# Order of the expert passes, two state fetches and three output tiles in a two-layer backbone step

## What was changed

Pass 0 is now followed by the passes with two blocks, then by those with one block, and the last. The slots of the tokens in the scratch tensor, the table of experts by pass and the addresses of fetches and stores follow from that order, and `pool_pick` stands between the same two loops, so that it now runs after the passes with two blocks. The first two states `CN` are fetched ahead of the wait for the rows and their transfers. In the output projection's first unit, the third tile of tokens comes ahead of the second.

```diff
@@ pe_mixer1
             n_tile(pe, U_OUTC, 0, Hh[:, 0, :], Hl[:, 0, :], True, False)
-            pe.wait_ge(rd_done, NM)
-            n_tile(pe, U_OUTC, 1, Hh[:, 0, :], Hl[:, 0, :], True, False)
             pe.wait_ge(ht_made, HM - 1)
             pe.wait_ge(modc_read, cols_before(LATE[1] - 1))
-            n_tile(pe, U_OUTC, 2, Hh[:, 0, :], Hl[:, 0, :], True, False).then_inc(unit_used, 1)
+            n_tile(pe, U_OUTC, 2, Hh[:, 0, :], Hl[:, 0, :], True, False)
+            pe.wait_ge(rd_done, NM)
+            n_tile(pe, U_OUTC, 1, Hh[:, 0, :], Hl[:, 0, :], True, False).then_inc(unit_used, 1)
@@ pool_mixer1
             pool.wait_ge(nat_copied, 1)
+            for u in range(2):
+                h, d, r = unit(u)
+                pool.dma_start(CN[:, d, 0:128], a["state_C"][0, 0, d, h]).then_inc(cn_in[d], 16)
             pool.wait_ge(row_out, 64)
...
                 if u >= 2:
                     pool.wait_ge(num_made, u - 1)
-                pool.dma_start(CN[:, d, 0:128], a["state_C"][0, 0, d, h]).then_inc(cn_in[d], 16)
+                    pool.dma_start(CN[:, d, 0:128], a["state_C"][0, 0, d, h]).then_inc(cn_in[d], 16)
@@ pool_table (slots of the tokens)
-            pool.tensor_scalar(over, cs, 128.0, -128.0, ALU.mult, ALU.add)
-            ch.step(pool.tensor_scalar(near, cd, 256.0, None, ALU.mult))
+            pool.tensor_scalar(over, cs, 128.0, None, ALU.mult)
+            pool.tensor_scalar(over2[:, 7:8], cd[:, 7:8], 256.0, 128.0, ALU.mult, ALU.add)
+            pool.tensor_tensor(far, cs, sgl, ALU.subtract)
+            ch.step(pool.tensor_scalar(near, cd, 256.0, -128.0, ALU.mult, ALU.add))
...
-            ch.step(pool.tensor_scalar(far, far, 128.0, 128.0, ALU.mult, ALU.add))
+            ch.step(pool.tensor_scalar(far, far, 128.0, None, ALU.mult))
+            ch.step(pool.tensor_tensor(far, far, over2[:, 7:8].to_broadcast([128, NE]), ALU.add))
...
@@ pe_experts (act_experts and dve_experts likewise)
             pe_pass(pe, 0, 0, False, (0, 1))
-            first, twins = passes(pe)
-            with pe.Fori(1, first) as p:
-                pe_pass(pe, p, 0, False, (0,))
-            with pe.Fori(1, twins + 1) as q:
-                pe_pass(pe, q + first - 1, q, True, (0, 1))
-            pe_pass(pe, first + twins, 0, False, (), twins, final=True)
+            n2, n = passes(pe)
+            with pe.Fori(1, n2 + 1) as p:
+                pe_pass(pe, p, p, True, (0, 1))
+            with pe.Fori(n2 + 1, n) as p:
+                pe_pass(pe, p, 0, False, (0,), n2)
+            pe_pass(pe, n, 0, False, (), n2, final=True)
@@ pool_experts
             pool_norm(pool, ch, 2)
             pool_norm_load(pool, 3)
-            with pool.Fori(1, first) as p:
-                fetch(0, p + 1, p * 128 + 128)
-                store(0, p + 1, p * 128)
+            with pool.Fori(1, n2 + 1) as p:
+                fetch(0, p + 1, p * 256 + 128)
+                fetch(1, p, p * 256 + 256)
+                store(0, p + 1, p * 256 - 128)
+                store(1, p, p * 256)
                 stored(0, p + 1)
+                stored(1, p)
             pool_pick(pool, ch)
-            with pool.Fori(1, twins + 1) as q:
-                at = nc.s_assert_within(q * 256 + first * 128 - 256, 128, 128 * (NBMAX + 1) - 512)
-                fetch(0, q + first, at + 256)
-                fetch(1, q, at + 384)
-                store(0, q + first, at)
-                store(1, q, at + 128)
-                stored(0, q + first)
-                stored(1, q)
-            n = first + twins
+            with pool.Fori(n2 + 1, n) as p:
+                fetch(0, p + 1, n2 * 128 + p * 128 + 128)
+                store(0, p + 1, n2 * 128 + p * 128)
+                stored(0, p + 1)
```

More of the change, by code:

```diff
@@ L1955, in pool_table @@
             pool.tensor_scalar(cap, dbl, 192.0, None, ALU.mult)
-            pool.tensor_scalar(over, cs, 128.0, -128.0, ALU.mult, ALU.add)
-            ch.step(pool.tensor_scalar(near, cd, 256.0, None, ALU.mult))
+            pool.tensor_scalar(over, cs, 128.0, None, ALU.mult)
+            pool.tensor_scalar(over2[:, 7:8], cd[:, 7:8], 256.0, 128.0, ALU.mult, ALU.add)
+            pool.tensor_tensor(far, cs, sgl, ALU.subtract)
+            ch.step(pool.tensor_scalar(near, cd, 256.0, -128.0, ALU.mult, ALU.add))
             pool.memset(cap[:, 0:1], 128.0)
             pool.memset(cap[:, 7:8], 128.0)
-            pool.tensor_tensor(far, cs, sgl, ALU.subtract)
-            ch.step(pool.tensor_tensor(near, near, over[:, 7:8].to_broadcast([128, NE]), ALU.add))
-            pool.tensor_scalar(near[:, 7:8], near[:, 7:8], 256.0, None, ALU.add)
+            pool.tensor_tensor(near[:, 7:8], over2[:, 7:8], over[:, 7:8], ALU.add)
             pool.memset(near[:, 0:1], 0.0)
-            ch.step(pool.tensor_scalar(far, far, 128.0, 128.0, ALU.mult, ALU.add))
+            ch.step(pool.tensor_scalar(far, far, 128.0, None, ALU.mult))
+            ch.step(pool.tensor_tensor(far, far, over2[:, 7:8].to_broadcast([128, NE]), ALU.add))
             ch.step(pool.tensor_tensor(far, far, cap, ALU.subtract))
@@ L1985, in pool_counts @@
             k16 = C("iota16", 1).unsqueeze(2).to_broadcast([1, 16, NE])
[L1986 to L1989, removed]
+            pool.tensor_copy(ctl_f[0:1, 0:1], cd[0:1, 7:8])
+            pool.tensor_scalar(ctl_f[0:1, 1:2], cs[0:1, 7:8], cd[0:1, 7:8], 1.0, ALU.add, ALU.add)
+            ch.step(pool.tensor_scalar(mark[0:1, :], cs[0:1, :], cd[0:1, 7:8], None, ALU.add))
+            pool.tensor_tensor(eid[:, :, 0:NE], k16, cd[0:1, :].unsqueeze(1).to_broadcast([1, 16, NE]), ALU.subtract)
             ch.step(pool.tensor_tensor(eid[:, :, NE:2 * NE], k16, mark[0:1, :].unsqueeze(1).to_broadcast([1, 16, NE]),
@@ L2029, in passes @@
             eng.wait_ge(route_step, 7)
-            first = eng.value_load(ctl[0:1, 0:1], min_val=2, max_val=11)
-            twins = eng.value_load(ctl[0:1, 1:2], min_val=1, max_val=5)
-            return first, twins
+            n2 = eng.value_load(ctl[0:1, 0:1], min_val=1, max_val=5)
+            n = eng.value_load(ctl[0:1, 1:2], min_val=3, max_val=12)
+            return n2, n
         def turns(p, q):
@@ L2065, in sp_experts @@
                     sp.dma_start(dst, src).then_inc(moe_full[v % MRING], 16)
-            first, twins = passes(sp)
-            with sp.Fori(0, first + twins) as j:
+            n2, n = passes(sp)
+            with sp.Fori(0, n) as j:
                 e = sp.value_load(ctl[0:1, bass.ds(j + 2, 1)], min_val=0, max_val=NE - 1)
@@ L2182, in act_experts @@
             act_pass(act, 0, 0, False, (0, 1))
-            first, twins = passes(act)
-            with act.Fori(1, first) as p:
+            n2, n = passes(act)
+            with act.Fori(1, n2 + 1) as p:
+                act_pass(act, p, p, True, (0, 1))
+            with act.Fori(n2 + 1, n) as p:
                 act_pass(act, p, 0, False, (0,))
-            with act.Fori(1, twins + 1) as q:
-                act_pass(act, q + first - 1, q, True, (0, 1))
-            act_pass(act, first + twins, 0, False, (), last=True)
+            act_pass(act, n, 0, False, (), last=True)
         def dve_pass(dve, p, q_, twin, nxt, last=False, ch=None):
@@ L2275, in dve_experts @@
             dve_pass(dve, 0, 0, False, (0, 1))
-            first, twins = passes(dve)
-            with dve.Fori(1, first) as p:
+            n2, n = passes(dve)
+            with dve.Fori(1, n2 + 1) as p:
+                dve_pass(dve, p, p, True, (0, 1))
+            with dve.Fori(n2 + 1, n) as p:
                 dve_pass(dve, p, 0, False, (0,))
-            with dve.Fori(1, twins + 1) as q:
-                dve_pass(dve, q + first - 1, q, True, (0, 1))
-            dve_pass(dve, first + twins, 0, False, (), True, ch)
+            dve_pass(dve, n, 0, False, (), True, ch)
         def pe_pass(pe, p, q_, twin, nxt, twins=None, final=False):
@@ L2400, in pool_experts @@
             pool_counts(pool, ch)
-            first, twins = passes(pool)
+            n2, n = passes(pool)
             pool.wait_ge(scattered, 96)
@@ L2405, in pool_experts @@
             pool.dma_start(hsn[0], tok[128:256, :]).then_inc(tok_in[0], 16)
-            pool.dma_start(hsn[1], tok[bass.ds(first * 128 + 128, 128), :]).then_inc(tok_in[1], 16)
+            pool.dma_start(hsn[1], tok[256:384, :]).then_inc(tok_in[1], 16)
             pool.sem_inc(yb_free[1], 1)
@@ L2452, in pool_experts @@
             pool.sem_inc(pool_pass, 1)
-            pool.wait_ge(tok_turned[1], twins + 1)
+            pool.wait_ge(tok_turned[1], n2 + 1)
             pool.sem_inc(pool_pass, 1)
```

## The computation

```python
g = g.transpose(2, 0, 3, 1); ig = g[0::2]; lf = jax.nn.log_sigmoid(g[1::2])
h_f, Cf, nf, mf = _mlstm_chunkwise(q, k, v, ig[0], lf[0], C0[:, 0], n0[:, 0], m0[:, 0])
h_b, Cb, nb, mb = _mlstm_chunkwise(flip(q), flip(k), flip(v), flip(ig[1]), flip(lf[1]), C0[:, 1], n0[:, 1], m0[:, 1])
hs = h_f + flip(h_b)
hn = (hs - mu) * lax.rsqrt(var + LN_EPS) * head_g
out = (jax.nn.sigmoid(o) * hn) @ w_out
x = _post_norm(x, out, gate, g, b, alpha)
# experts: D_FF_EXPERT = 1792
top_val, top_idx = lax.top_k(h @ router_w + router_b, 2)
top_w = jax.nn.softmax(top_val, axis=-1)
for e in range(8):
    gate, up = jnp.split(h @ w_gu[e], 2, axis=-1)
    y = y + combine[..., e:e + 1] * ((jax.nn.silu(gate) * up) @ w_down[e])
```

## Baseline

| | |
|---|---|
| time, median of 3 runs (lowest to highest) | 1445.26 us (1443.14 to 1448.24) |
| the profiled execution's own time | 1446.22 us |
| its span | 1444.6 us |
| TensorE (PE) busy | 1357.8 us, 94% |
| VectorE (DVE) busy | 942.7 us, 65% |
| ScalarE (ACT) busy | 771.7 us, 53% |
| GpSimd (POOL) busy | 205.9 us, 14% |
| moved by DMA | 362.98 MB, mean 251 GB/s |
| granted TensorE clock, mean | 0.988 |

### Its profile

One profiled execution on the slowest core, in us unless ns is written; L12 is line 12 of the kernel. 1 busy time (PEld: TensorE's weight loads), 2 busy tenths in 40 slices (PEclk: granted clock), 3 DMA queues, 4 the chain that ended last, 5 costly groups with the idle time before them and its releaser, 6 DMA issues.

```text
span 1444.6 us, 21261 instructions
## 1 busy us (share of the span) xinstructions
PE 1357.8 (94%) x6883; PEld 1113.2 (77%) x6883; DVE 942.7 (65%) x1234; ACT 771.7 (53%) x1172; POOL 205.9 (14%) x282
## 2 busy tenths in 40 slices
PE   6999889999999989998879899799999999999996
PEld 2766468999999979986557687688888888788784
DVE  0425557363333475323886799999999999866797
ACT  1423555233233353332434687588888888755683
POOL 0010000080000002303330463200000000040020
PEclk9999999999999999999999999899999999999998
DMA  9786664459444524436656599999999999997691
GB/s 329 236 287 238 213 223 120 138 193 367 123 123 130 143 62 132 123 125 236 241 210 207 190 373 366 371 371 367 371 368 372 368 366 371 366 367 222 227 359 58
DMA packets 271285, 362.98 MB, mean 251 GB/s; under 512 B 17006, under 2 KB 225164, under 8 KB 271084
## 3 DMA queue, kind: packets, MB, share of 16 engines
q1 hardware_dynamic: 258602, 321.58, 67.4%
q0 software_dynamic: 12368, 40.44, 7.5%
q10 hardware_dynamic: 242, 0.01, 0.0%
HBM read 340.15 MB, written 20.76 MB: 250 GB/s over the span
## 4 chain that ended last, share of the span: by engine, by line
PE 76%; DVE 9%; issue 4%; ACT 4%; DMA 4%; SPq 3%; POOL 0%; DVEq 0%; ACTq 0%
PE PS L2326 22%; PE PS L508 14%; PE PS L2334 10%; PE PS L484 7%; PE PS L485 7%; PE PS L486 7%; PE PS L633 2%; SPq L2072 2%; DMA raw<-in_moe_w_gu 1%; DVE wlo L2093 1%; ACT whi L2089 1%; DMA BIG<-in_poolm 1%; DMA raw<-in_ada_w 1%; PE PS L2294 1%; PE PS L658 1%
## 5 line engine op out<-in xcount | busy, mean ns | idle before, releaser
L460 DVE TENSOR_TENSOR wlo<-raw,whi 128x1024 fp32r<-128x1024 f32 x130 | 168.1, 1319 | 225.9 <-ACT whi L457 225.6
L2093 DVE TENSOR_TENSOR wlo<-BIG,whi 128x1024 fp32r<-128x1024 f32 x216 | 267.5, 1256 | 38.8 <-ACT whi L2089 34.4
L2089 ACT ACTIVATE whi<-BIG 128x1024 fp32r<-128x1024 f32 x216 | 227.7, 1059 | 51.7 <-PE PS L2326 21.7
L2326 PE MATMUL PS<-whi,Hh 128*128 128x512 f32 x560 | 223.8, 400 | 1.7 <-DVE wlo L2093 1.2
L2093 DVE TENSOR_TENSOR wlo<-raw,whi 128x1024 fp32r<-128x1024 f32 x162 | 202.7, 1264 | 30.9 <-ACT whi L2089 28.0
L2326 PE MATMUL PS<-wlo,Hh 128*128 128x512 f32 x560 | 218.3, 390 | 0.0
L484 PE MATMUL PS<-Hh,whi 128*128 128x384 f32 (+1 forms) x624 | 209.0, 335 | 4.0 <-DVE Hl L797 2.2
L486 PE MATMUL PS<-Hh,wlo 128*128 128x384 f32 (+1 forms) x624 | 207.6, 333 | 0.0
L485 PE MATMUL PS<-Hl,whi 128*128 128x384 f32 (+1 forms) x624 | 207.4, 332 | 0.0
L2326 PE MATMUL PS<-whi,Hl 128*128 128x512 f32 x504 | 197.2, 391 | 0.0
L2089 ACT ACTIVATE whi<-raw 128x1024 fp32r<-128x1024 f32 x162 | 171.2, 1059 | 42.0 <-PE PS L2334 20.1
(11 more groups left out here) (409 smaller groups left out, 1932.7 us busy)
## 6 DMA issues: line engine op xcount, KB each, us to landing
raw<-in_moe_w_gu SPq DMA_DIRECT2D x252, 256.0 KB, 7.0
BIG<-in_moe_w_gu SPq DMA_DIRECT2D x252, 256.0 KB, 6.9
raw<-in_ada_w SPq DMA_DIRECT2D x96, 512.0 KB, 5.2
BIG<-in_moe_w_down SPq DMA_DIRECT2D x90, 512.0 KB, 8.4
raw<-in_ffn_w_gu SPq DMA_DIRECT2D x44, 512.0 KB, 4.8
raw<-in_moe_w_down SPq DMA_DIRECT2D x36, 512.0 KB, 8.0
raw<-in_w_in_c SPq DMA_DIRECT2D x32, 512.0 KB, 4.1
scr_tok<-BIG POOLq DMA_DIRECT2D x27, 512.0 KB, 10.7
```

What stands on the lines that cost most here:

```text
L460: self.eng.tensor_tensor(wlo[:, s, :], raw[:, s, :], whi[:, s, :].bitcast(f32), ALU.subtract).then_inc(lo_made, 1)
L2089: act.activation(whi[:, slot(v), :], moe_raw(v), ACT.Copy).then_inc(hi_made, 1)
L2093: dve.tensor_tensor(wlo[:, slot(v), :], moe_raw(v), whi[:, slot(v), :].bitcast(f32), ALU.subtract).then_inc(lo_made, 1)
L2326: last = pe.matmul(PS[:, 6 * b + c % 2, :], lhs, wt[:, s, 512 * k:512 * k + 512], start=(q == 0 and k == 0 and i == 0), stop=(q == 3 and k ...
```

## Measured

Run time stayed within half a per cent, down by 0.43%.

The changed kernel takes 1437.26 us (median of 6 runs, 1435.51 to 1439.39) beside 1445.37 us for the kernel before (6 runs, 1443.14 to 1448.24). These two medians lie 8.1 us apart; the ratio that the text goes by, 0.9957 with an interval of 0.9945 to 0.997, is not their quotient and means 6.2 us less (4.3 to 8.0). In the later runs the kernel before had medians of 1442.82 and 1443.2 us, 5.6 and 5.9 us above the changed kernel. The profiled execution took 1438.94 us, its span 1437.3 us. In the kernel after, the products are L2330 and L2338 (before: L2326 and L2334), ScalarE's copies L2093 and VectorE's splits L2097 (before: L2089 and L2093), and the copy that ends a pass of experts L2153 (before: L2149).

A forecast was written before the change was run, and what follows sets the result against it. The prediction took the expert passes as bound by TensorE, with nothing to spare in a pass with one block. Its terms, -8 - 1.5 + 1.5 - 1.4 - 0.5, gave about -10 us: 1435 us, between 1429 and 1443.

The forecast's parts named there:

- The stall behind pass 0: Behind pass 0, beside GpSimd's normalisation: the pass with two blocks put there absorbs most of TensorE's lag, saving 8 of 10.6 us.
- slots filled early: Expert passes: the DMA fills its fourteen slots early, so later passes with one block idle less, 1.5 us saved.
- The picking: Picking arithmetic (17.31 us of GpSimd) moves into a pass with one block, where VectorE is busy longer: 1.5 us added.
- The earlier state fetch: In the mixer, fetching the first states earlier was put at 0.5 us saved.
- The output tiles: In the output projection, the third output tile fills a wait of 1.6 us: 1.4 us saved.

## Afterwards

### Why the forecast time was met though several of its steps missed

The main cause: the expert passes of the kernel before (pass 0, then passes 1 to 7, of which six have one block of tokens and one has two, then the last pass) had two limits of about 10 us each, hidden behind one another: GpSimd's normalisation, which holds up VectorE (it splits the weights for TensorE) behind pass 0, and the loads of weights. The new order lifts both in passes 1 to 7, but gives most of that back in the last pass, where the loads come too late. With the order of the expert passes alone changed, the kernel took 1441.67 us, 2.5 us less than before (ratio 0.9983, 0.9973 to 0.9994): 9.1 us less in passes 1 to 7, 6.7 us more in the last pass. The rest of the 6.2 us that the whole change saved (ratio 0.9957, 0.9945 to 0.997) is put down to the mixer and its output tiles, as the only other edits.

- *The stall behind pass 0 would mostly be absorbed by the pass with two blocks: 8 of 10.6 us.* This held in the trace: TensorE idles 1.8 us beside the normalisation at full clock, where it had idled 8.6 us and then run at 0.56. The stalled pass took 73.4 us where its like take 60.7, and the pass with two blocks takes 105.8 us beside the normalisation where it took 103.7 beside the picking: 10.6 of 12.7 us were absorbed, and 9.0 with the order alone. The pace was put at 0.65 of a pass with one block; 60.7 and 103.7 us for as many units give 0.59. But the stall was not the price by itself. With the normalisation alone moved away, the stall went and the time did not change (ratio 1.0005, 0.9993 to 1.0017): ScalarE then waited 32.1 us for loads in 280 us, instead of 4.4. With both the normalisation moved and 8% less to load, the kernel before took 1430.84 us (ratio 0.9916), with 11.2 us less in passes 1 to 7. The new order needs both of its effects for its gain: the pass with two blocks gives VectorE time and also lets the loads run ahead.
- *The stage was said to be bound by TensorE, with the loads as a side term: slots filled early, 1.5 us saved.* This step failed. The 1.5 us did not come: a pass with one block takes 60.7 us before and after. And these passes use weights a little faster than 368 GB/s bring them: 60.7 us with loads in stock, 62.5 us without (the kernel before with the normalisation moved away), so the fourteen slots of loaded weights are a stock that drains. Before, the pass with two blocks lay just ahead of the last pass and filled them up for the end. Now six passes with one block follow it; the queue of the loads last waits for a free slot in the second of them, and in the last pass TensorE issues 14, 8 and 14 instructions in 5 us where 23 are usual: 8.7 us lost in the profiled execution. That this is the loads is shown by the changed kernel with 8% less to load: its last pass took 81.9 us, about the 82.2 us of the kernel before, instead of 90.9 us. The forecast had no term for it. In the last pass the loads also share the DMA with GpSimd's transfers, 3.15 MB from 1347 to 1400 us where the whole pass before it had 1.05 MB; how much of the 8.7 us these take is not shown.
- *The picking (GpSimd's `pool_pick`) would cost 1.5 us in a pass with one block.* Little of this is seen: beside it TensorE was busy 49.56 us of 50 with 228 instructions, the same as without it, and the pass took 61.1 us where the next took 60.7. VectorE's splits of the weights, which took 3.1 to 3.4 us beside the normalisation, stayed at 1.21 to 1.47 us.
- *The earlier state fetch: 0.5 us.* The mechanism was not priced from its own wait. TensorE waited 2.5 to 2.8 us for the first state, and in the kernel before the granted clock was 0.60 to 0.72 in the 5 us behind that wait; with the fetch alone moved, the second unit's numerator (the product of its weights with the values and the state) came 2.3 to 2.8 us sooner and the kernel took 1442.32 us beside 1443.2 us (ratio 0.999, 0.998 to 1.0). How much of the 2.8 us reaches the end is open within 0 to 2.9 us, so the time does not tell whether 0.5 us was too small.
- *The output tiles: 1.4 us.* From VectorE's last row of the mixer (757.40 us before, 753.11 us after) to the transposes behind the output projection (790.48 and 785.36 us) it took 33.1 us before and 32.25 us after, so 0.8 us, and the term was too large; with the order of the expert passes alone, or the state fetch alone, it was 33.1 us. The tiles are thus told apart by the trace, not by a run of their own.

So the sum forecast -10 us and the change brought -6.2 us. Larger savings than forecast ahead of the expert passes and in passes 1 to 7 (in the profiled executions 5.1 us, of which 1.2 us were there before the edits act, and 10.6 us, where 1.9 and 8 had been forecast) made up for about half of a loss of 8.7 us at the end that had not been thought of. That the time still fell into the range is in part luck.

VectorE's splits of 128x1024, which read two operands in SBUF, took 3.1 to 3.4 us beside the normalisation and 1.22 us without; its operations with one operand in PSUM took 0.41 to 0.42 us in the same stretch, as elsewhere. The Trainium skill, "SBUF — State Buffer", section "Who interferes with whom", says that a VectorE instruction with two inputs in SBUF contends with a GpSimd instruction that reads SBUF, and that one with at most one SBUF input, outside the two-port modes, does not. The trace agrees on both.

The rate of the DMA, 367 to 371 GB/s over windows of 50 us in the changed kernel's passes with one block, is what the stock is refilled at. The Trainium skill, "DMA: Bandwidth & Descriptors", section "Where 436 GB/s comes from", puts the HBM limit of a core at about 358 GB/s, half of what a stack gives its two cores, and the vendor's cost model at 368. The trace lies at the second figure and a little above the first.

### What to carry to other kernels

Where two resources are both near their limit, a stall on one is a holiday for the other: ask what the waiting time was used for before it is booked as a saving, and lift both at once in an experiment. A prefetch ring gives a stock, not a rate: put the stage that fills it just ahead of the place where nothing else can hide a late load, or follow the stock to the end of the program. The releaser that a trace names may only have ended just before the wait did, without being waited for (here VectorE's L1653, 0.1 us before): check it against what the program waits for; a second trace of a kernel with the same wait can name the true one.

### What the runs showed of the hardware that was not expected

GpSimd and VectorE slowed each other while both read and wrote SBUF behind pass 0 of the kernel before. These are the first two of GpSimd's six operations, and VectorE's operations from 889.95 us on (start us, us):

```profile
889.60 2.42 POOL L920 TENSOR_TENSOR X<-X,BIG 128x1024 f32<-128x1024 f32 x1 [6.25 <-DMA scr_tok<-BIG]
892.11 3.26 POOL L921 TENSOR_TENSOR X<-X,BIG 128x1024 f32<-128x1024 f32 x1
```

```profile
889.95 6.51 DVE L2093 TENSOR_TENSOR wlo<-BIG,whi 128x1024 fp32r<-128x1024 f32 x2 [0.24 <-ACT whi L2089]
896.38 0.41 DVE L2206 TENSOR_TENSOR BIG<-BIG,PS 128x256 f32<-128x256 f32 x1
896.71 3.09 DVE L2093 TENSOR_TENSOR wlo<-BIG,whi 128x1024 fp32r<-128x1024 f32 x1
```

GpSimd's 128x1024 additions and products took 2.42 us for the first one, at whose start no split was running, and 3.2 to 3.4 us for the five others, each begun while one was; the splits went from 1.22 to 3.1 to 3.4 us. The smaller picking operations fared otherwise: beside a pass with one block they kept GpSimd busy for 25.5 us (989.4 to 1015.8 us) instead of 15.6 us beside the pass with two blocks before, and VectorE did 27 instructions in these 26.4 us, as many as usual (48 or 49 in 50 us).
